# A two-layer hybrid trunk on one Trainium2 core: the first two expert tiles picked by 0/1 products, decayed keys as one exponential, and another order in the cross attention

## The chip, the core and the metric

The kernel runs on one core of a Trainium2 chip, in float32 throughout. A core has TensorE (PE: matrix products and transpositions, with a separate weight load, PEld), VectorE (DVE), ScalarE (ACT), GpSimd (POOL) and a queue that only starts transfers (SP). They run at the same time and wait for each other by semaphores. The metric is the device time of one execution in microseconds (us); lower is better.

## What is computed

Two layers over 512 tokens of width 1024. Cut to what matters here:

```
per layer:
  # 1a. gated linear recurrence, 4 heads, 128 channels (HGRN2)
  k      = (1 - lb) * sigmoid(-z)                      # z: the raw forget gate, per head
  log_f  = log(lb + (1 - lb) * sigmoid(z));  b = cumsum(log_f)
  scores[t, s] = sum_d q[t,d] * k[s,d] * exp(b[t,d] - b[s,d])     for s <= t
  # 1b. sparse attention over selected keys; both projected and added to x
  # 2. cross attention, 4 heads, into 256 memory tokens
  q = rms_norm(h @ w_q);  p = softmax(q k^T / sqrt(128));  x += (p v) @ w_o
  # 3. mixture of experts: best of 4 groups, best 2 of its 4 experts (16 experts in all)
  out[n] = sum over the 2 chosen experts e of gate[n,e] * swiglu_e(rms_norm(x)[n])
```

The sequence is 4 tiles of 128 tokens (`T = 4`); 1024 channels are 8 tiles of 128 (`K = 8`).

## The kernel before

Each engine has one program, written out by hand; it loops over the two layers. The order in which TensorE makes its products is one list, `PRODUCTS`; product number n goes to PSUM bank n mod 8, and an entry of the list may start only when the product eight places before it has been emptied by ScalarE or VectorE (`EMPTIED`). A wait for a product is a wait for its place in this list. Weights come by SP into a ring of four slots, each loaded again when TensorE has counted it used (`w_used`).

**The recurrence.** For each of 4 heads the decay is split into 7 levels (`HALVES` 64 to 1): within blocks of 2·half tokens, the later half's queries meet the earlier half's keys, both scaled relative to the block's middle. Per level n: VectorE makes `diff` (512 wide: `BB`, the running sum of log f, less its value at the block's middle) in `DE` or `EQ`; ScalarE takes two exponentials of it, 256 wide each (L1253 for the keys' half, L1254 for the queries'); GpSimd multiplies the key `KK` by the first (`kL`, L1454), VectorE the query `QQ` by the second (`qL`, L1778); TensorE makes four 128x128 products (L778), and VectorE copies them by mask into `SCT` (L1787). Beside each level TensorE makes a quarter of another product (`side_steps`, L759). At the end of a head VectorE makes the difference to the end of each tile (L1822), ScalarE takes three exponentials (L1267 to L1269; then `ends`), GpSimd multiplies (`XX`, L1460, `kd_ready`), TensorE transposes it (`kdT`) and makes the eighth product, the state's `dS` and the output `o`. VectorE has meanwhile subtracted the next head's logarithms (`log_decays`, L1751) and summed them (`sums`, four scans, L1757; they wait for `ends`, since they overwrite `BB`). `KK` itself is one VectorE operation (L1794) from `E1 = exp(-z)` and `S1 = 1/(1+E1)`, which ScalarE makes in `forget`.

**The cross attention.** For each tile t: the query product `qx` (16 records of TensorE, L615), ScalarE's copy and head norms (`head_tile`), VectorE's scaling (L1918, `qx_ready`), the transposition `qxT`, ScalarE's copy to `QT` (L1116), two logit products `lx` (L880), VectorE's maxima, ScalarE's exponentials, VectorE's normalisation, the transpositions `pxT` and VectorE's copies (L1938), the value product `px` and two output products `xx`. In TensorE's list `qx 1` stands ahead of `qxT 0` and `lx 0, 1`, then `qx 2`, `qxT 1`, `pxT 0, 1`, `lx 2, 3`, `px 0`, `qx 3`, `qxT 2`, and so on; ScalarE's order is `queries_x(1)` ahead of `queries_transposed(0)`.

**The experts.** After the last cross product VectorE works out, in some fifty small operations, which two experts each token takes, its rank among that expert's tokens (`rank`, L2017, from one small product of TensorE, L963 and L964), and from it the row of the expert buffer for each token (`slots`, L2033). GpSimd then scatters the 512 token rows (`XB` in `XC`) twice, by eight indirect transfers, to `expert_tokens` in HBM (L1470), waits for them, and loads the first four tiles of 128 rows back over `XB` (L1479). Tile q holds the tokens of expert q; there are 16, and more if an expert has over 128 tokens. For each tile TensorE makes eight transpositions of the rows (`tokens_transposed`, L994), VectorE scales them by the norm's gain (L2070), and TensorE makes `first_layer` (16 records, L615), the transposition of the hidden values (L1013) and `second_layer`. Later tiles are loaded one by one (L1491) when TensorE's products allow. SP loads each tile's weights.

Of the kernel before, what the change touches and what calls it, by code (L numbers as in the profile page):

```python
# [8 lines left out]
ALU = mybir.AluOpType  # L9
# [64 lines left out]
FILLS = TILES // FILL  # L74
MOE_UNITS = ["gu0", "gu1", "gu2", "dn0", "gu3", "dn1"]
# [68 lines left out]
def cross_products():  # L144

    def pair(name, t):
        return [(name, 2 * t), (name, 2 * t + 1)]

    def halves(name, t):
        return [(name, t, 0), (name, t, 1)]  # L150
    out = [("qx", 0)] + halves("hxT", T - 1) + [("qx", 1), ("qxT", 0)] + pair("lx", 0) + [("qx", 2), ("qxT", 1)]
    out += pair("pxT", 0) + pair("lx", 1) + [("px", 0), ("qx", 3), ("qxT", 2)]
    out += pair("pxT", 1) + pair("lx", 2) + [("px", 1)] + halves("xx", 0) + [("qxT", 3)]
    out += pair("pxT", 2) + pair("lx", 3) + [("px", 2)] + halves("xx", 1) + halves("hfT", 0)
    out += pair("pxT", 3) + halves("xx", 2) + [("px", 3)] + halves("hfT", 1) + halves("xx", 3)
    return out + halves("hfT", 2) + halves("hfT", 3) + [("rt",), ("rank",)]
# [46 lines left out]
ON_VECTOR = ("hT", "hxT", "hfT", "q", "lv", "dS", "lg", "pv", "xa", "xo", "pxT", "xx", "rt", "rank")  # L203
# [10 lines left out]
for h in range(1, HEADS):  # L214
    EMPTIED["dve"].remove(("q", h))
    EMPTIED["dve"].insert(EMPTIED["dve"].index(("dS", h - 1)) + 1, ("q", h))

# [23 lines left out]
    "forget", "queries",  # L241
# [10 lines left out]
    "slots_ready",  # L252
    "lb_ready", "levels_zero",
# [8 lines left out]
LATE_SIGNALS = ["slots_ready", "in_moe", "moe_loads", "moe_product", "silu", "moe_dve_emptied", "moe_act_emptied",  # L262
# [54 lines left out]
def hybrid_block(nc, x, mem, positions, w_in, b_wqb, b_wqidx, w_out, x_wq, x_wk, x_wv, x_wo,  # L317
                 w_re, w_gu, w_dn, colparams, rowparams, lb_raw, freqs, ident, masks, zeros, out):
    ctx = ExitStack()
    with ctx:  # L320
# [72 lines left out]
        one_lb = sb("one_lb", [HEADS])  # L393
# [10 lines left out]
        E1, L1, L2, S1 = (XC[:, 512 * n:512 * n + 512] for n in range(4))  # L404
# [10 lines left out]
        BB, KK, QQ, SCT, KDT, XX = (AB[:, 512 * n:512 * n + 512] for n in range(6))  # L415
# [33 lines left out]
        rn_o = take_small(T * HEADS).rearrange("p (t n) -> p t n", t=T)  # L449
        widx = take_small(T * IDX_HEADS).rearrange("p (t n) -> p t n", t=T)  # L450
# [18 lines left out]
        KIN = KIT.rearrange("p (t n) -> p t n", t=T)  # L469
        KI = SC[:, 0, 0:T * N_KI].rearrange("p (t n) -> p t n", t=T)  # L470
# [111 lines left out]
        def _(pe):  # L582
# [5 lines left out]
            with pe.Fori(0, DEPTH) as L:  # L588
# [176 lines left out]
                for h in range(HEADS):  # L765
                    for n in range(LEVELS + 1):
# [5 lines left out]
                        if n == LEVELS:  # L772
                            pe.wait_ge(sem["kd_ready"], h + 1)
# [96 lines left out]
                def queries_x(t):  # L870
                    emptied(pe, sem, "hxT", t, 1)
                    token_product(("qx", t), t, w, WIDTH)
# [46 lines left out]
                qx_transposes(0)  # L919
# [3 lines left out]
                qx_transposes(1)  # L923
                for t in range(T):
# [9 lines left out]
                    if t == 0:  # L934
                        queries_x(3)
                        used()
                        qx_transposes(2)
                    elif t < T - 1:
                        project_x(2 * t - 2)
                        project_x(2 * t - 1)  # L940
                        if t == 1:
                            qx_transposes(3)
                        else:
# [22 lines left out]
                for name in PRODUCTS[-BANKS:]:  # L966
# [3 lines left out]
                pe.wait_ge(sem["slots_ready"], 2)  # L970
                pe.sem_inc(sem["in_moe"], 1)
                more_turns = pe.value_load(table[0:1, TAB_TURNS:TAB_TURNS + 1], min_val=MOE_TURNS - 1,
                                           max_val=MOE_TURNS - 1 + MAX_EXTRA)
# [11 lines left out]
                def tokens_transposed(i, q, at):  # L985
                    pe.wait_ge(x_in[q % TURN], L * (MOE_TURNS * 16) + extra_before * 16 + i * 16 + (q // TURN + 1) * 16)
                    for n in range(2):
# [5 lines left out]
                        for k in range(4):  # L993
                            last = nc.tensor.transpose(bank[:, k * P:(k + 1) * P],  # L994
                                                       XB[:, q % TURN, (4 * n + k) * P:(4 * n + k + 1) * P], idn)
                        last.then_inc(made, 1)
# [34 lines left out]
                def tile(i, q, last=False):  # L1031
                    at = PER_TILE * q if q else 2
                    first_layer(i, q, at)
                    if not last:
                        tokens_transposed(i, q + 1, at + 1)
# [11 lines left out]
                tokens_transposed(0, 0, 0)  # L1047
                tile(0, 0)
                with pe.Fori(0, more_turns) as i:
# [11 lines left out]
        def _(act):  # L1061
# [22 lines left out]
            with act.Fori(0, DEPTH) as L:  # L1084
# [122 lines left out]
                act.wait_ge(sem["lb_ready"], 1)  # L1207

                def forget(h):
# [3 lines left out]
                    em.empty(nc.scalar.activation(E1, bank, ACT.Exp, scale=-1.0), "f", h)  # L1213
                    act.wait_ge(sem["act_emptied"], em.count)
                    own.done(nc.scalar.activation(L1, E1, ACT.Ln, bias=1.0))
                    own.done(nc.scalar.activation(L2, E1, ACT.Ln, bias=1.0, scale=lb[:, h:h + 1]))
                    own.need()
                    nc.scalar.activation(S1, L1, ACT.Exp, scale=-1.0).then_inc(sem["forget"], 1)
# [30 lines left out]
                for h in range(HEADS):  # L1249
                    for n, half in enumerate(HALVES):  # L1250
                        d = (DE, EQ)[n % 2].rearrange("p (b two i) -> p b two i", two=2, i=half)
                        act.wait_ge(sem["diff"], h * (LEVELS + 1) + n + 1)
                        own.done(nc.scalar.activation(d[:, :, 0, :], d[:, :, 0, :], ACT.Exp, scale=-1.0))  # L1253
                        nc.scalar.activation(d[:, :, 1, :], d[:, :, 1, :], ACT.Exp).then_inc(sem["decay"], 1)  # L1254
                        if h and n == 1:
# [8 lines left out]
                    act.wait_ge(sem["diff"], (h + 1) * (LEVELS + 1))  # L1264
                    act.wait_ge(sem["kL"], (h + 1) * LEVELS)
                    act.wait_ge(sem["qL"], (h + 1) * LEVELS)
                    own.done(nc.scalar.activation(DE, BB, ACT.Exp))  # L1267
                    own.done(nc.scalar.activation(e_end, BB.rearrange("p (t i) -> p t i", t=T)[:, :, P - 1], ACT.Exp))
                    nc.scalar.activation(EQ, EQ, ACT.Exp, scale=-1.0).then_inc(sem["ends"], 1)  # L1269
# [68 lines left out]
                queries_x(0)  # L1338
                queries_x(1)
                queries_transposed(0)  # L1340
                exponentials_x(0)
                exponentials_x(1)
                queries_x(2)
                queries_transposed(1)
                exponentials_x(2)
                exponentials_x(3)
                attended_x(0)
                queries_x(3)
                queries_transposed(2)
# [58 lines left out]
        def _(pool):  # L1408
# [22 lines left out]
            with pool.Fori(0, DEPTH) as L:  # L1431
# [9 lines left out]
                for h in range(HEADS):  # L1441
                    for n, half in enumerate(HALVES):
                        v = [a.rearrange("p (b two i) -> p b two i", two=2, i=half)[:, :, 0, :] for a in (KLS[n % 2], KK, (DE, EQ)[n % 2])]
                        pool.wait_ge(sem["decay"], h * LEVELS + n + 1)
                        pool.wait_ge(sem["b_ready"], h + 1)
                        if n >= 2:
                            pool.wait_ge(sem["product"], PRODUCTS.index(("lv", h, n - 2)) + 1)
                        elif h:
                            pool.wait_ge(sem["product"], PRODUCTS.index(("kdT", h - 1)) + 1)
                        if h * LEVELS + n:  # L1450
                            pool.wait_ge(sem["kL"], h * LEVELS + n)
                        else:
                            pool.wait_ge(sem["levels_zero"], 1)
                        nc.gpsimd.tensor_tensor(v[0], v[1], v[2], ALU.mult).then_inc(sem["kL"], 1)  # L1454
                    if h + 1 == HEADS:
                        gate(T - 2)
                    pool.wait_ge(sem["ends"], h + 1)
                    pool.wait_ge(sem["product"], PRODUCTS.index(("lv", h, LEVELS - 2)) + 1)
# [689 lines left out]
```

## Time and profile before

| | |
|---|---|
| median of 3 runs | 1534.87 us (1533.2 to 1535.02) |
| the profiled execution's own time | 1534.87 us |
| its span, first to last instruction | 1533.3 us |
| TensorE busy | 1360.1 us (89%) |
| VectorE, ScalarE, GpSimd busy | 705.4, 477.6, 147.6 us |
| mean granted clock of TensorE | 0.951 of full |

A row of the profile gives a start (us from the span's start) and a length or a sum; "L615" is line 615 of the kernel before, and many rows of TensorE carry the line of the helper that issues them. "[3.19 <-ACT QT L1116]" is time that the engine stood idle just before, and what ended it. The granted clock is 1.00 at 2.4 GHz and 0.50 at 1.2 GHz. Both layers show the same pattern, some 747.5 us apart (the first layer's head norms and experts repeat in the second).

### The profile page before, as it was taken

To read this page: it belongs to the slowest core of one execution; us is meant where nothing else is said; L and a number is where in the kernel's file an instruction comes from. 1 tells how busy PE (TensorE), PEld (TensorE's weight loads), DVE (VectorE), ACT (ScalarE), POOL (GpSimd) and SP (SyncE) were. 2 spreads that over 40 slices of the span, in tenths; PEclk is the share of its full clock that TensorE was granted. 3 is DMA by queue.
4 is the path that set the end of the run, shared out by engine and by line. 5 is a ranking of instruction groups with operands and counts; after the bars stand their busy time and mean duration, and the time that the engine had idled before them with its cause. 6 is when DMAs were issued, how large, how long until landed. Compare 5 with 4: busy or idle time off the path is not lost. (4 is left out here: it accounts for less than half of the span.)

```text
span 1533.3 us, 15275 instructions
## 1 busy us (share of the span) xinstructions
PE 1360.1 (89%) x4737; PEld 737.8 (48%) x4738; DVE 705.4 (46%) x1597; ACT 477.6 (31%) x1281; POOL 147.6 (10%) x191
## 2 busy tenths in 40 slices
PE   5999998998998929999799999998899894799992
PEld 2544545665545614444355444455564453344441
DVE  3263798976423321111134539989672244112112
ACT  4434714544223301111143345345431322011110
POOL 1100002220000020100020000122100001100002
PEclk9999999999999959999999999999999897799997
DMA  9771310004112156999762130100402024499975
GB/s 310 294 295 55 110 55 1 1 1 165 55 55 110 56 192 227 353 383 356 267 235 71 55 110 0 55 1 1 165 1 99 11 110 159 169 346 345 345 279 192
DMA packets 92920, 233.56 MB, mean 152 GB/s; under 512 B 8433, under 2 KB 11057, under 8 KB 92849
## 3 DMA queue, kind: packets, MB, share of 16 engines
q1 hardware_dynamic: 70688, 159.18, 28.7%
q0 software_dynamic: 18304, 67.15, 11.3%
q10 hardware_dynamic: 3856, 6.35, 1.3%
q8 instruction: 36, 0.59, 0.2%
q14 instruction: 36, 0.29, 0.1%
HBM read 188.62 MB, written 44.04 MB: 152 GB/s over the span
## 5 line engine op out<-in xcount | busy, mean ns | idle before, releaser
L615 PE MATMUL bank<-ring,HT 128*128 128x512 f32 (+1 forms) x1184 | 510.1, 585 | 11.2 <-DVE QT L2085 4.0
L615 PEld LDWEIGHTS bank<-ring,HT 128*128 128x128 f32 x1184 | 223.5, 193 | 261.5 <-issue 242.9
L2076 DVE TENSOR_TENSOR QT<-KT,bank 128x256 f32<-128x256 f32 x32 | 13.5, 421 | 236.9 <-ACT KT L1380 236.9
L615 PE MATMUL bank<-ring,XC 128*128 128x512 f32 x256 | 119.5, 607 | 0.9 <-issue 0.9
L615 PE MATMUL bank<-AR,QT 128*128 128x512 f32 x256 | 115.6, 594 | 1.6 <-DVE QT L2085 1.0
L1380 ACT ACTIVATE KT<-bank 128x256 f32<-128x256 f32 x32 | 12.3, 385 | 261.5 <-PE bank L615 261.5
L759 PE MATMUL bank<-HT,ring 128*128 128x512 f32 x192 | 91.4, 599 | 0.0
L994 PE MATMUL bank<-idn,XC 128*128 128x128 f32 x256 | 35.0, 282 | 46.3 <-DMA XC<-expert_tokens 46.3
L1388 ACT ACTIVATE HT<-bank 128x512 f32<-128x512 f32 x64 | 38.2, 597 | 105.6 <-PE bank L615 105.6
L615 PEld LDWEIGHTS bank<-AR,QT 128*128 128x128 f32 x256 | 46.1, 190 | 49.6 <-issue 48.1
L615 PEld LDWEIGHTS bank<-ring,XC 128*128 128x128 f32 x256 | 46.8, 195 | 45.3 <-issue 45.3
L994 PEld LDWEIGHTS bank<-idn,XC 128*128 128x128 f32 x256 | 31.2, 146 | 62.5 <-DMA XC<-expert_tokens 46.7
L1906 DVE TENSOR_TENSOR X<-X,bank 128x512 f32<-128x512 f32 x32 | 22.0, 687 | 85.4 <-PE bank L615 85.4
L1787 DVE COPY_PREDICATED AR<-mask,bank 128x512 f32<-128x512 uint8 x64 | 46.6, 728 | 26.5 <-PE bank L778 26.4
L1115 ACT ACTIVATE AR<-bank 128x512 f32<-128x512 f32 x44 | 26.2, 596 | 103.9 <-PE bank L615 73.3
L2070 DVE TENSOR_TENSOR HT<-bank,cols 128x512 f32<-128x512 f32 x64 | 41.2, 682 | 34.5 <-PE bank L994 34.5
L615 PE MATMUL bank<-ring,KT 128*128 128x512 f32 x128 | 56.4, 593 | 0.0
L1611 DVE TENSOR_TENSOR HT<-bank,cols 128x512 f32<-128x512 f32 x48 | 30.7, 684 | 53.7 <-PE bank L622 53.7
L1470 POOL DMA_INDIRECT expert_tokens<-XC,slots x16 | 15.6, 976 | 405.5 <-DVEq L2034 401.3
L1677 DVE SCALAR_TENSOR_TENSOR TOK<-TOK,small,rows 128x128 f32<-128x128 f32 x64 | 18.2, 347 | 77.9 <-ACT small L1100 77.9
L1726 DVE MATCH_REPLACE8 SC<-small,SC 128x256 f32<-128x256 f32 (+2 forms) x96 | 51.2, 540 | 0.0
L1197 ACT ACTIVATE AR<-bank 128x256 f32<-128x256 f32 (+2 forms) x96 | 44.5, 496 | 18.9 <-PE bank L726 15.9
(276 smaller groups left out, 1980.0 us busy)
## 6 DMA issues: line engine op xcount, KB each, us to landing
ring<-in_w_gu SPq DMA_DIRECT2D x32, 2048.0 KB, 12.4
AR<-in_w_dn SPq DMA_DIRECT2D x32, 1024.0 KB, 14.7
ring<-in_w_in SPq DMA_DIRECT2D x12, 2048.0 KB, 9.2
XC<-expert_tokens POOLq DMA_DIRECT2D x32, 512.0 KB, 7.5
expert_outputs<-HT POOLq DMA_DIRECT2D x32, 512.0 KB, 6.5
expert_tokens<-SC POOLq DMA_DIRECT2D x6, 2048.0 KB, 23.1
ring<-in_w_out SPq DMA_DIRECT2D x4, 2048.0 KB, 7.9
ring<-in_x_wk SPq DMA_DIRECT2D x2, 2048.0 KB, 10.7
```

Of the source, the lines that this page charges most:

```text
L615: last = nc.tensor.matmul(bank, a, b, start=n == 0, stop=n == len(pairs) - 1)
L759: nc.tensor.matmul(banks[n % BANKS], a, b, start=k == 0, stop=k == K - 1)
L994: last = nc.tensor.transpose(bank[:, k * P:(k + 1) * P], XB[:, q % TURN, (4 * n + k) * P:(4 * n + k + 1) * P], idn)
L1115: ins = nc.scalar.activation(dst, bank, ACT.Copy) if scale is None else \
L1197: em.empty(nc.scalar.activation(RELU[:, n % N_RELU, 0:(t + 1) * P], bank[:, 0:(t + 1) * P], ACT.Relu), "si", t, h)
L1388: nc.scalar.activation(YB[:, q % 2, n * 512:(n + 1) * 512], banks[(at + n) % BANKS], ACT.Copy)\
L1611: em.empty(nc.vector.tensor_tensor(HT[:, 4 * n:4 * n + 4, t * P:(t + 1) * P], bank, each(cols[:, gain + 4 * n:gain + 4 * n + 4], P), ALU.m ...
L1677: own.done(nc.vector.scalar_tensor_tensor(v, v, rn_h[:, s, h:h + 1], rows[:, gain:gain + DH], ALU.mult, ALU.mult))
L1726: step_of[t] = own.done(nc.vector.match_replace(sc, top8[:, t - 1, :], sc, TAKEN))
L1787: em.empty(nc.vector.copy_predicated(out4, over(mask[:, n, :], T), bank), "lv", h, n)
L1906: em.empty(nc.vector.tensor_tensor(X[:, t, s], X[:, t, s], em.take(key, t, n), ALU.add), key, t, n)
L2070: tt(XT[:, q % 2, 4 * n:4 * n + 4, :], bank, each(gain, P), ALU.mult)\
```

## The change

Three parts.

*Keys.* The logarithm of the key is added to the exponent. ScalarE makes `c_lb = ln(1 - lb)` once per layer; VectorE makes `E1 = z + ln(1 + exp(-z))` (the forget bank plus `L1`; it now empties that bank) and `BK = BB + E1`. `diff` takes its keys' half from `BK` and its queries' half from `BB`, in one operation with a four-level access pattern; ScalarE's exponential with `c_lb` as bias gives the level's decayed key directly (`kL`) and, at the head's end, `XX`. GpSimd keeps only the gates. `S1`, `one_lb` and VectorE's product for `KK` are gone; ScalarE makes `KK` by one exponential (`keys`, after level 2). `kL` of level n waits on ScalarE's queue for product `lv n-2`, as GpSimd's did.

*Cross attention.* The transposition `qxT t-1` is put between the fourth and the fifth of the eight steps of `qx t` (two banks open), and the list, ScalarE's and VectorE's orders follow; VectorE scales the next queries between the maxima and the normalisation of a tile; one `qxT` goes between two output products.

*Expert tiles.* Rows of tiles 0 and 1 come from `XB` on the chip: `MARKS[token, slot]` is 1 where the token's rank in expert q equals the slot, and TensorE multiplies `XB` by it (4 token tiles accumulated, 8 channel tiles), which gives the transposed tile at once. Scatter and loads stay for the others.

```diff
-                pe.wait_ge(sem["slots_ready"], 2)
+                pe.wait_ge(sem["rows_scaled"], T)
                 pe.sem_inc(sem["in_moe"], 1)
-                more_turns = pe.value_load(...)
...
+                def tokens_marked(q, at):
+                    pe.wait_ge(sem["marks_ready"], q + 1)
+                    for n in range(2):
+                        bank = banks[(at + n) % BANKS]
+                        for k in range(4):
+                            last = group(bank[:, k * P:(k + 1) * P],
+                                         [(XB[:, t, (4 * n + k) * P:(4 * n + k + 1) * P], MARKS[:, q, t, :])
+                                          for t in range(T)])
+                        last.then_inc(made, 1)
...
                     first_layer(i, q, at)
-                    if not last:
+                    if q == 0:
+                        tokens_marked(1, at + 1)
+                    elif not last:
                         tokens_transposed(i, q + 1, at + 1)
                     unit_used(i, at + 1)
...
-                tokens_transposed(0, 0, 0)
+                tokens_marked(0, 0)
                 tile(0, 0)
+                pe.wait_ge(sem["slots_ready"], 2)
+                more_turns = pe.value_load(...)
...
# GpSimd
                 pool.wait_ge(scattered, L * (ACTIVE * T * 16) + ACTIVE * T * 16)
+                pool.wait_ge(sem["moe_product"], 5)
-                for q in range(TURN):
+                for q in range(MARKED_TILES, TURN):
                     pool.dma_start(XB[:, q, :], XG[q * P:(q + 1) * P, :]).then_inc(x_in[q], 16)
...
# VectorE, behind the rank
+                do(nc.vector.scalar_tensor_tensor(chosen_rank, chosen, -float(MARK), rank, ALU.mult, ALU.add))
+                def marks(q):
+                    tt(MARKS[:, q], over(ranks, T), each(chosen_rank[:, :, q], P), ALU.is_equal)\
+                        .then_inc(sem["marks_ready"], 1)
+                marks(0)
...                                   # slots, then the first entries of the table, then:
+                tokens(0, 0, 0)
+                marks(1)
...                                   # the rest of the table, the gates, slots_ready 2
# ScalarE, a level
-                        own.done(nc.scalar.activation(d[:, :, 0, :], d[:, :, 0, :], ACT.Exp, scale=-1.0))
                         nc.scalar.activation(d[:, :, 1, :], d[:, :, 1, :], ACT.Exp).then_inc(sem["decay"], 1)
+                        nc.scalar.activation(k[:, :, 0, :], d[:, :, 0, :], ACT.Exp, scale=-1.0,
+                                             bias=c_lb[:, h:h + 1]).then_inc(sem["kL"], 1)
...
# TensorE, cross attention
+                    turned, bank = open_bank("qxT", t - 1), open_bank("qx", t)
+                    for k in range(K):
+                        if k == K // 2:
+                            pe.wait_ge(sem["qx_ready"], t)
+                            for h in range(HEADS):
+                                last = nc.tensor.transpose(turned[:, h * P:(h + 1) * P],
+                                                           TOK[:, (t - 1) % 2, h * P:(h + 1) * P], idn)
+                            close(last)
+                        last = nc.tensor.matmul(bank, HT[:, k, t * P:(t + 1) * P], w[:, k, :], ...)
+                    close(last)
```

## Rows read from the trace of the kernel before

**Rows 1.** TensorE's waits, both layers together: us in total, times, longest.

```profile
PE bank L994 <- DMA XC<-expert_tokens: 46.3, 2, 23.2
PE bank L880 <- ACT QT L1116: 14.6, 6, 3.2
PE bank L778 <- DVE CB L1778: 10.2, 8, 2.9
PE bank L622 <- POOL AR L1460: 2.8, 6, 0.5
```

**Rows 2.** Windows of TensorE, cross attention of both layers: length, busy, granted clock (PEclk).

```profile
453.20:459.60 6.40, 6.34 (x12) 0.51 0.00 0
468.80:473.20 4.40, 4.39 (x17) 0.61 0.02 4
1200.80:1207.20 6.40, 6.38 (x12) 0.52 0.00 0
```

**Rows 3.** Timeline, cross attention, first layer: start, length, idle before.

```profile
444.92 0.69 DVE L1918 TENSOR_TENSOR TOK<-TOK,small 128x512 f32<-128x512 f32 x1 [1.26 <-ACT small L1100]
...
453.26 3.78 PE L880 MATMUL bank<-KXT,QT 128*128 128x256 f32 x8 [3.19 <-ACT QT L1116]
...
468.81 2.92 PE L880 MATMUL bank<-KXT,QT 128*128 128x256 f32 x8 [2.31 <-ACT QT L1116]
...
474.08 7.03 PE L615 MATMUL bank<-ring,HT 128*128 128x512 f32 x16
...
486.57 1.95 PE L615 MATMUL bank<-CB,VX 128*128 128x128 f32 x16
```

**Rows 4.** Timeline, entrance to the experts, first layer.

```profile
542.23 0.22 DVE L2017 TENSOR_TENSOR SC<-SC,bank 128x64 f32<-128x64 f32 x1
...
546.25 1.09 POOL L1470 DMA_INDIRECT expert_tokens<-XC,slots  x1 [200.67 <-DVEq L2034]
...
564.46 1.97 PE L994 MATMUL bank<-idn,XC 128*128 128x128 f32 x8 [23.23 <-DMA XC<-expert_tokens]
...
567.31 9.49 PE L615 MATMUL bank<-ring,HT 128*128 128x512 f32 x16 [0.88 <-DVE HT L2070]
...
576.64 1.04 PE L994 MATMUL bank<-idn,XC 128*128 128x128 f32 x8
...
579.02 7.13 PE L615 MATMUL bank<-ring,HT 128*128 128x512 f32 x16 [0.85 <-DVE HT L2070]
```

**Rows 5.** Windows of TensorE, entrance to the experts: length, busy, granted clock.

```profile
564.40:572.20 7.80, 6.86 (x14) 0.50 0.43 166
```

**Rows 6.** Groups by form: total busy, mean ns of one.

```profile
L1932 DVE TENSOR_TENSOR CB<-CB,small 128x512 f32<-128x512 f32 x16 | 11.1, 692 | 0.5
L1216 ACT ACTIVATE XC<-XC,lb 128x512 f32<-128x512 f32 x8 | 5.7, 707 | 0.0
L1215 ACT ACTIVATE XC<-XC 128x512 f32<-128x512 f32 x8 | 5.0, 631 | 0.3
```

**Rows 7.** Timeline, the recurrence's second head and the start of its third, first layer.

```profile
279.46 0.41 DVE L1778 TENSOR_TENSOR AR<-AR,CB 128x256 f32<-128x256 f32 x1
...
286.41 2.38 DVE L1757 TENSOR_TENSOR_SCAN AR<-ones,XC 128x128 f32<-128x128 f32 x4
...
287.93 0.66 PE L622 MATMUL bank<-idn,AR 128*128 128x128 f32 x4 [0.47 <-POOL AR L1460]
...
289.52 0.73 DVE L1787 COPY_PREDICATED AR<-mask,bank 128x512 f32<-128x512 uint8 x1 [0.73 <-PE bank L778]
...
294.49 0.95 DVE L1778 TENSOR_TENSOR CB<-AR,CB 128x256 f32<-128x256 f32 x1
...
295.50 0.71 PE L778 MATMUL bank<-CB 128*128 128x128 f32 x4 [0.74 <-DVE CB L1778]
```

**Rows 8.** One head of the recurrence, start of level product to the next head's: length, busy of PE, PEld, DVE, ACT, POOL.

```profile
266.30:292.87 26.57, 24.57 (x122) 15.90 (x121) 23.73 (x47) 13.51 (x36) 7.42 (x8) 1.00 0.00 1
```

**Rows 9.** Loads of token tiles at L1491, from issue to landing.

```profile
DMA to landing us min/median/max: 4.5/8.1/10.4
```

## What the change was predicted to do

> **What bounds the kernel now.** TensorE is busy in 89% of the span, so the question for each part is whether it shortens TensorE's own path: a gap of TensorE, or work at the lower clock. I read its waits first [rows 1]. The largest is 46.3 us in two waits, one a layer, on the rows that come back from the expert buffer; then 14.6 us in six waits for the cross attention's transposed queries; then 10.2 us in eight waits for the recurrence's level queries; and 2.8 us for GpSimd's end-of-head product. Next the granted clock. Behind the gaps of the cross attention TensorE works at half clock for 6.4 us and then for part of 4.4 us (mean 0.61), in both layers alike [rows 2]; behind the gap at the experts it works at 0.50 for 7.8 us [rows 5]. Then the timelines, to see what is late next when one of these waits goes.
>
> **Cross attention.** The six waits are 14.6 us [rows 1], so 7.3 us a layer; two of the three stand at 453.26 (3.19 us) and 468.81 (2.31 us) [rows 3]. Clock: 6.4 us at 0.51 cost 3.1 us, 4.4 us at 0.61 cost 1.7 us [rows 2]. Together 12.1 us a layer are there to be had. Does the new order take them? The transposition of tile 0's queries now stands after half of `qx 1`. A whole `qx` is 7.0 us [rows 3], a half 3.4. The queries are scaled at 444.92 + 0.69 = 445.6 [rows 3], 3.0 us after `qx 1` starts (442.6, counted back from 453.26 by the gap, the transposition and the product, 3.2 + 0.4 + 7.0), so they are ready as the half ends; ScalarE's copy to `QT` then lies beside the second half, and the logits follow at once. For tiles 1 to 3 the head norms and the scaling want some 4 us after `qx t-1` ends; ahead of the transposition there are two logit products (1.8 us) and half a `qx` (3.4 us), for tiles 2 and 3 more. VectorE has two more maxima (0.7 us each) ahead of that scaling; it is still done over 1 us before its turn. What is late next: `px 0` waits for VectorE's copies of the transposed probabilities, which end about 0.6 us ahead of it. With no gap there is nothing behind which the clock fell here. I take 12.1 us a layer, **24.2 us**. Bounds: at the low end one in two of the waits stays (12 us), at the high end 24.2.
>
> **Entrance to the experts.** Before, from the rank (542.23 + 0.22 = 542.45) to the start of the second tile's `first_layer` (579.02) it is 36.6 us [rows 4]. The new path over the same stretch:
>
> - VectorE: `chosen_rank` 0.3 us (as L2017, 0.22, and a wait), `marks(0)` 128x512 at 0.69 [rows 6], the hand-over 0.1: 1.1 us.
> - `tokens_marked(0)`: 32 products of 128x128 in two records each, 64 records. The value product of the cross attention is the same form: 16 records in 1.95 us [rows 3], one each 0.11. So 7.0 us at full clock, where eight transpositions took 1.04 at full clock and 1.97 at half [rows 4].
> - Clock: TensorE has stood still and starts at 0.50. After the three gaps above full clock came back 6.4, 4.4 and 7.8 us after work resumed [rows 2, 5]; with 5.6 us the loss is 2.8 (bounds 2.2 and 3.9).
> - the hand-over through VectorE 0.9 [rows 4], `first_layer` 7.0 instead of 9.49 [rows 3, 4].
> - `tokens_marked(1)` 7.0 instead of 1.04.
> - from its end to the next `first_layer` 1.35, as now (577.68 to 579.02) [rows 4], and 0.4 for the register load of `more_turns`, which was hidden in the long wait and now stands between the first and the second tile; no row prices it alone (bounds 0 and 1.0).
>
> The sum is 1.1 + 7.0 + 2.8 + 0.9 + 7.0 + 7.0 + 1.35 + 0.4 = 27.6 us, so 9.0 us a layer, **18.0 us**. So the 23 us wait is not all won: some 14 us of it is spent on 112 more records and on the clock.
>
> What lies beside it. VectorE's `slots` come about 1 us later (0.3 + 0.7), so the first scatter moves from 546.25 to 547.3 [rows 4], and the eight end near 557.5. VectorE then waits for the first marked tile before the rest of the table and `slots_ready` 2, near 557; ScalarE's table load and GpSimd's register load wait for that and end ahead of `first_layer`'s end (near 561). GpSimd's loads of tiles 2 and 3 now wait for `tokens_marked(1)`, since they overwrite `XB`: issue near 569, landing 4.5 to 10.4 us later [rows 9]. Tile 2 is wanted after the second `first_layer`, 7 us plus 1.35 after that product: at the median 8.1 it just arrives, at 10.4 TensorE waits 2 us. I count 0, bounds 0 and 2.5 a layer. Queued behind on GpSimd are the semaphore clears and the load for the next turn, not wanted for tens of microseconds; SP's next weights wait for `unit_used`, now behind the marked tile instead of 1 us behind the product, with two tiles to spare. The added `ranks` scan stands in VectorE's wait for the router.
>
> **Recurrence.** ScalarE's work in a level is the same two exponentials; GpSimd's product goes, and with it a hand-over. But inside a head TensorE paces the levels: of 26.57 us a head it works 24.57, VectorE 23.73, ScalarE 13.51 [rows 8]. So only the edges count. *Start of the first head*: gap 2.9 us; without GpSimd's multiply and with VectorE's product free of it (0.95 at 294.49 beside GpSimd's, 0.41 at 279.46 alone [rows 7]) about 0.9 comes back. *End of a head*: the 0.47 us before the transposition goes, since ScalarE makes `XX` while TensorE is still busy. But VectorE is the later one there: it gains `E1 = z + L1` (0.69) ahead of the last `diff`, and `BK` (0.69 and a wait) behind the scans, against `KK`'s 0.75 saved after the head. At 286.41 the scans start as soon as `ends` allows, end at 288.8, and VectorE has 0.73 us idle before the last masked copy at 289.52 [rows 7]. Now `diff`, hence `ends`, is 0.7 later, with a dearer exponential 0.8 to 0.9, and `BK` takes the idle time and more: the copy starts about 1.0 us later, and the output product and the next head's first product with it. At the next head's start `KK` (0.75) and GpSimd's part go, and the 0.74 wait at 295.50 [rows 7] closes: net 0.3 us later per head. Three such edges, 0.9; the first head gives 0.9 back; **0 us** a layer. Bounds: all of the 2.9 and of three times 0.47 + 0.74 comes back (6.5 a layer, 13 in all), or three edges cost 1.0 each and the start gives nothing (6 in all). GpSimd's product there has no nearer row than these.
>
> One rule speaks against this part. An exponential with `lb` as a per-partition operand took 0.707 us, the same without it 0.631 [rows 6]; each of the 64 rewritten exponentials carries such a bias. The Trainium skill ("ScalarE: Activation LUTs", section "What ACT_TABLE_LOAD costs") says each such pointer operand adds about 93 ns. By the row 64 of them are 4.9 us of ScalarE's time, by the rule 6.0 us, had it no cover; ScalarE's 13.51 of 26.57 us is the cover, and only the eight at the heads' ends show, within the 0.8 to 0.9 above.
>
> **Sum.** 24.2 + 18.0 + 0 = 42.2 us. The profiled execution took 1534.87 us (span 1533.3), the median of the runs itself; so 1534.9 - 42.2 = 1492.7, rounded to **1492.5 us**.
>
> **Rivals.**
>
> 1. *As above*: 24 us from the cross attention, 16 to 20 from the experts, the recurrence within 4: 1487 to 1499. Chance 0.60.
> 2. *The recurrence gains too.* VectorE's level product takes 0.95 us beside GpSimd's multiply at 294.49 [rows 7]; if VectorE runs ahead without such company, the edges close, up to 13 us: 1480 to 1486. Against it: the added VectorE work stands in the very place where it is last. Chance 0.15. The Trainium skill ("GPSIMD Engine Reference", section "Key points") says that GpSimd shares its SBUF interfaces with VectorE and contends with instructions of two SBUF inputs; by that rule the sum would be this rival's.
> 3. *The cross attention keeps half of its loss*, because ScalarE or VectorE is late at the new place and the clock falls behind the shorter gap: plus 12, 1500 to 1507. For it: the first transposition has no slack, and a gap of 2.3 us was enough for a fall. Chance 0.12.
> 4. *The marked tiles are dearer*: TensorE waits for tile 2 in both layers (2.5 each) and the clock stays low as long as after the long gap (1.1 each), the register load costs 1 us: plus 8, 1500. Chance 0.10, within the range.
> 5. *Slower than before*: ScalarE, which now also waits in its own queue for product `lv n-2` before each `kL`, becomes the pace of the levels. A level takes 2.6 us of TensorE; the 56 levels must each grow by 42/56 = 0.75 us for the gains to be gone. ScalarE works half of a head [rows 8] and `lv n-2` is done a level earlier, so chance 0.02. Above 1538.
> 6. *The change does not do what it says* (one of the two larger parts gives nothing by a wait that takes its place): 1511 to 1517. Chance 0.01.
>
> **How the numbers follow.** Time 1492.5. Cases 1 and 4 and half of 2 and 3 make 0.8; the range 1483 to 1502 holds them. No change within 0.2% (3 us), which is about what a measurement of this kernel can tell from none, has no case of its own: 0.01. Faster by more 0.97, slower by more 0.02.
>
> **What the changed profile would show.** The wait on `XC` from `expert_tokens` gone, TensorE starting 64 records about 1.1 us after the rank, the first few us of them at 0.50, and the second `first_layer` about 27.6 us after it. No gap over 0.5 us and PEclk 1.00 from `qx 1` to the router. A head of the recurrence at 26.6 to 26.9 us, with the wait before the transposition gone and a longer one before the output product. Wrong if a new wait stands before the tile 2 transpositions, before `qxT 0`, or before each level product.

## The result, and the profile after

The kernel after takes 1479.74 us (median of 4 runs, 1477.76 to 1482.13), the one before, run beside it, 1534.03 us (4 runs, 1530.42 to 1535.02): a ratio of 0.9651, with a 95% interval of 0.9628 to 0.9674. It gained 54 us where 42 were forecast, and the time lies 3.3 us below the range. The rows that follow are of a profiled execution with a span of 1480.6 us.

TensorE's waits in the kernel after, as in [rows 1] (total, times, longest):

```profile
PE bank L983 <- DVE SC L2046: 11.2, 2, 5.6
PE bank L813 <- DVE ST L1877: 4.8, 8, 0.6
PE bank L787 <- DVE CB L1819: 4.5, 2, 2.3
PE bank L623 <- DVE KT L2061: 4.5, 2, 2.3
PE bank L808 <- DVE AR L1828: 3.1, 8, 0.4
```

The three largest rows of [rows 1] are gone: no wait on `expert_tokens`, none on `QT`, and of the eight waits for level queries only the two at the layers' starts. Longer is the wait of the output product behind VectorE's last masked copy: 3.1 us in eight waits (L808), where it was 1.6 in eight (L799).

The clock and the work in the stretches of [rows 2, 5, 8], in this order: two of the cross attention, TensorE's restart in the experts and what follows, one head, and last the attention's output transpositions. Columns: length; busy PE, PEld, DVE, ACT, POOL; granted clock.

```profile
443.00:449.40 6.40, 6.40 (x23) 3.87 (x22) 1.36 (x3) 2.75 (x9) 0.00 (x0) 1.00 0.00 0
458.00:462.40 4.40, 4.40 (x25) 3.24 (x24) 3.74 (x9) 3.35 (x15) 0.00 (x0) 1.00 0.02 4
527.50:532.10 4.60, 4.51 (x21) 4.51 (x22) 3.18 (x16) 0.00 (x0) 0.87 (x1) 0.50 0.27 112
532.10:537.10 5.00, 5.00 (x45) 4.87 (x44) 0.69 (x1) 0.00 (x0) 3.78 (x5) 0.99 0.78 311
266.53:291.65 25.12, 24.08 (x122) 15.98 (x121) 22.18 (x48) 14.22 (x36) 0.00 (x0) 1.00 0.00 1
346.80:353.60 6.80, 5.98 (x17) 3.57 (x16) 2.05 (x9) 3.42 (x9) 0.00 (x0) 0.50 1.02 384
```

A head is 25.12 us where it was 26.57. Its end and the start of its first level product, the entrance to the experts and the new place of the first transposition, on the timeline, against [rows 3, 4, 7]:

```profile
267.67 0.42 DVE L1819 TENSOR_TENSOR CB<-AR,CB 128x256 f32<-128x256 f32 x1
...
286.31 1.37 DVE L1794 TENSOR_TENSOR_SCAN AR<-ones,XC 128x128 f32<-128x128 f32 x4 [0.37 <-ACT small L1323]
286.52 0.60 PE L630 MATMUL bank<-idn,AR 128*128 128x128 f32 x4
...
287.71 0.69 DVE L1797 TENSOR_TENSOR AR<-AR,XC 128x512 f32<-128x512 f32 x1
...
288.32 0.72 DVE L1828 COPY_PREDICATED AR<-mask,bank 128x512 f32<-128x512 uint8 x1
...
289.19 1.13 PE L808 MATMUL bank<-AR 128*128 128x128 f32 x8 [0.44 <-DVE AR L1828]
...
443.07 0.60 PE L890 MATMUL bank<-idn,TOK 128*128 128x128 f32 x4
443.51 3.60 PE L893 MATMUL bank<-ring,HT 128*128 128x512 f32 x8
446.94 1.89 PE L903 MATMUL bank<-KXT,QT 128*128 128x256 f32 x8
...
526.33 0.22 DVE L2055 TENSOR_TENSOR SC<-SC,bank 128x64 f32<-128x64 f32 x1
...
526.84 0.69 DVE L2061 TENSOR_TENSOR KT<-JUNK 128x512 f32<-128x512 f32 x1
...
527.59 9.58 PE L623 MATMUL bank<-KT,XC 128*128 128x128 f32 x64 [2.26 <-DVE KT L2061]
...
531.23 1.09 POOL L1504 DMA_INDIRECT expert_tokens<-XC,slots  x1 [189.32 <-issue]
...
538.04 7.11 PE L623 MATMUL bank<-ring,HT 128*128 128x512 f32 x16 [0.88 <-DVE HT L2088]
...
544.98 7.31 PE L623 MATMUL bank<-KT,XC 128*128 128x128 f32 x64
...
553.16 1.12 PE L623 MATMUL bank<-ring,HT 128*128 128x512 f32 x2 [0.65 <-DVE HT L2088]
```

The four scans take 1.37 us; in [rows 7] they took 2.38. That row is the centre of what follows. L1797 is the new `BK`, and the last masked copy (L1828) follows it at once. From the two traces, stage by stage and per layer: recurrence -4.3 us, attention between it and the cross attention +0.7, cross attention -13.0, from the rank product to the first hidden transposition -9.7. With +0.7 us ahead of the first recurrence and -1.1 ahead of the second this is the 52.7 us of span within a few tenths.

### The profile page after: what moved, and what is told of

Same layout as the page of the kernel before. It is cut to its first block, busy times and chain, and to the rows that moved or that the text cites. A ratio compares the mean times of both kernels' runs of the same rounds, so it can differ in the third digit from the quotient of the medians.

```text
span 1480.6 us, 15563 instructions
## 1 busy us (share of the span) xinstructions
PE 1370.9 (93%) x4961; PEld 762.0 (51%) x4962; DVE 694.4 (47%) x1611; ACT 483.5 (33%) x1283; POOL 87.8 (6%) x123
## 4 chain that ended last, share of the span: by engine, by line
PE 88%; DVE 5%; issue 3%; ACT 2%; DMA 1%; POOL 0%; DVEq 0%; POOLq 0%; SPq 0%; ACTq 0%
PE bank L623 61%; PE bank L767 6%; PE bank L630 4%; PE bank L787 3%; PE bank L734 3%; PE bank L893 3%; PE bank L656 2%; PE bank L1014 2%; PE bank L823 1%; PE bank L731 1%; PE bank L903 1%; DVE AR L1828 1%; PE bank L813 0%; PE bank L1045 0%; ACT JUNK L1131 0%
## 5 line engine op out<-in xcount | busy, mean ns | idle before, releaser
L623 PE MATMUL bank<-ring,HT 128*128 128x512 f32 (+1 forms) x1088 | 460.5, 578 | 10.8 <-DVE QT L2131 3.9
L623 PEld LDWEIGHTS bank<-ring,HT 128*128 128x128 f32 x1088 | 202.8, 190 | 235.2 <-issue 217.1
L1828 DVE COPY_PREDICATED AR<-mask,bank 128x512 f32<-128x512 uint8 x64 | 46.6, 729 | 28.6 <-PE bank L787 28.3
L1234 ACT ACTIVATE AR<-bank 128x256 f32<-128x256 f32 (+2 forms) x96 | 44.4, 496 | 18.9 <-PE bank L734 15.9
L2131 DVE COPY QT<-bank 128x256 f32<-128x256 f32 x32 | 13.6, 424 | 76.5 <-PE bank L1045 76.5
L1758 DVE MAX8 small<-SC 128x8 f32<-128x256 f32 (+2 forms) x96 | 48.5, 544 | 0.1
L767 PEld LDWEIGHTS bank<-HT,ring 128*128 128x128 f32 x192 | 33.5, 194 | 24.4 <-issue 24.4
```

What stands on the lines that cost most here:

```text
L623: last = nc.tensor.matmul(bank, a, b, start=n == 0, stop=n == len(pairs) - 1)
L767: nc.tensor.matmul(banks[n % BANKS], a, b, start=k == 0, stop=k == K - 1)
L1234: em.empty(nc.scalar.activation(RELU[:, n % N_RELU, 0:(t + 1) * P], bank[:, 0:(t + 1) * P], ACT.Relu), "si", t, h)
L1758: step_of[t] = own.done(nc.vector.max(top8[:, t - 1, :], sc))
L1828: em.empty(nc.vector.copy_predicated(out4, over(mask[:, n, :], T), bank), "lv", h, n)
```

## The experiments

Each ratio is against the kernel before, run on the same chip in turn with it; the interval is 95%.

**The three parts, each by itself.** The edit is the diff of the change, cut to one part. The keys alone:

> The kernel before with the key part of the change alone. By the prediction on record it gives nothing (0, bounds 13 us faster to 6 slower): the four scans at a head's end still take 2.38 us, the last masked copy comes 1.0 us later and a head stays at 26.6 to 26.9 us. Theory now, from the changed kernel's profile: VectorE all but stands still while GpSimd works on two SBUF operands; with GpSimd's products gone the four scans take 1.37 us and the level query product 0.42, a head takes 25.1 us. Then the part alone is 8 to 10 us faster than before, as the stage's two 5.0 us in the changed kernel's trace say.

Measured: 1517.3 us (1513.34 to 1518.25), 0.9868 (0.9849 to 0.9888): 18.9 us by the medians, about twice the 8 to 10 expected. A head is 25.12 us, as in the whole change, so the 1.45 us a head belong to this part and to nothing around it. The recurrence gives 8.7 us (4.4 and 4.3) of the 16.6 by which the span fell, and that is what was expected. Another 6.5 us lie in the cross attention, whose code is untouched here. It has the same gaps of 3.18, 2.31 and 1.82 us ahead of its logits, yet it spends 8.6 us of a layer at half clock in place of 15.2: less behind the first gap, and none behind the second.

```profile
449.70:456.10 6.40, 6.38 (x16) 4.03 (x17) 3.39 (x9) 2.04 (x8) 0.00 (x0) 0.75 0.00 0
463.70:468.10 4.40, 4.36 (x26) 3.79 (x27) 3.99 (x11) 2.23 (x9) 0.00 (x0) 1.00 0.02 4
```

These stretches of the keys alone begin where the two of [rows 2] begin, at the end of the gap; there the clock was 0.51 and 0.61.

> The kernel before with the cross attention's order alone. Prediction on record: 24.2 us faster (12.1 a layer: 7.3 of gaps, 4.8 of clock). The changed kernel's trace has the stage 13.0 us a layer shorter; if the parts do not lean on each other, 24 to 26 us faster. Rival: part of it is lent by the other parts, then under 20.

Measured: 1508.55 us (1506.92 to 1509.12), 0.9821 (0.9805 to 0.9838): 27.6 us by the medians, above the 24 to 26 expected. Of the 27.9 us by which the span fell, 25.0 lie in the cross attention, and 1.7 in the first layer's recurrence, which the edit doesn't touch. In the trace no gap over 0.5 us is left in the cross attention, and the clock doesn't fall until the router.

> The kernel before with the marked expert tiles alone. Prediction on record: 18.0 us faster. The changed kernel's trace gives 9.9 us a layer from the router's end to the second first_layer: 19 to 20 us faster. Rival: the time depends on when the clock comes back after work resumes (4.6 us there), so 16 to 20.

Measured: 1516.65 us (1516.43 to 1516.94), 0.9873 (0.9857 to 0.989). The stretch from the rank product to the first hidden transposition falls from 37.6 and 37.5 us to 27.9 in both layers, as in the whole change.

Against the medians of before beside them the three gains are 18.9, 27.6 and 19.5 us, 66 together, and the whole change has 54: they don't add.

> The changed kernel without its key part: the recurrence as before, cross attention and marked tiles changed. The recurrence takes 4.3 us a layer more (8.6 in all) whatever the rest does, heads at 26.57. The parts alone save 19, 28 and 20 us, 66 in sum, against 55 together; in keys_alone 6.5 us of the 19 came from the cross attention, whose gaps were the same but behind which TensorE was at half clock for 8.6 us instead of 15.2. If that is the overlap, it is not there here, where the cross attention has no gaps: 8 to 12 us slower than the changed kernel, 1488 to 1492. Rival (the key part is worth its 19 us here too): 1499.

Measured: the change without its keys takes 1490.93 us (1487.22 to 1492.43), 0.971 (0.9681 to 0.9739), 45 us under before. So the keys are worth 9 us on top of the others, by the ratios, and 19 alone, where the cross attention's clock gains too, which the new order gains anyway. That this makes up the whole difference is not shown.

**Whose time was the scans' 2.38 us?** In [rows 7] GpSimd's `XX` product runs beside the scans. First the kernel before with this one product moved to VectorE, ahead of the scans:

```diff
 # GpSimd, end of a head
-                    nc.gpsimd.tensor_tensor(XX, KK, EQ, ALU.mult).then_inc(sem["kd_ready"], 1)
 # VectorE, behind the wait for ends
+                    dve.wait_ge(sem["product"], PRODUCTS.index(("lv", h, LEVELS - 2)) + 1)
+                    dve.wait_ge(sem["kL"], (h + 1) * LEVELS)
+                    nc.vector.tensor_tensor(XX, KK, EQ, ALU.mult).then_inc(sem["kd_ready"], 1)
```

> The kernel before, with only GpSimd's 512-wide end-of-head product (XX) made by VectorE just ahead of the scans; all level products stay on GpSimd. Same arithmetic. If GpSimd's product is what stretches the scans, they fall from 2.38 us to about 1.4, VectorE has done both (0.69 + 1.4) earlier than the scans alone before, TensorE's 0.47 us wait ahead of the transposition goes: 0.3 to 0.6 us a head, 2 to 4 us in all. If the scans' 2.38 us are their own length, they end 0.7 us later, the last masked copy is no earlier than before, and the time is the same or up to 1 us longer.

Measured: 1526.18 us (1524.0 to 1527.25), 0.9934 (0.9916 to 0.9952). More work for VectorE, and a head fell from 26.57 to 25.88 us:

```profile
286.00 0.67 DVE L1826 TENSOR_TENSOR AR<-AR,CB 128x512 f32<-128x512 f32 x1
286.60 1.36 DVE L1752 TENSOR_TENSOR_SCAN AR<-ones,XC 128x128 f32<-128x128 f32 x4
```

VectorE does the product in 0.67 us and the scans in 1.36, together less than the scans alone took beside GpSimd. The head is 0.69 us shorter because the product is ready sooner, after 0.67 us of VectorE in place of 1.44 of GpSimd: TensorE's 0.47 us wait ahead of the transposition [rows 7] is gone, and all behind it moves up. The shorter scans let that happen but don't show their own worth here. The last masked copy still waits for TensorE, 0.47 us where it was 0.73 [rows 7]:

```profile
288.42 0.73 DVE L1782 COPY_PREDICATED AR<-mask,bank 128x512 f32<-128x512 uint8 x1 [0.47 <-PE bank L778]
```

At 2.38 us the scans would have ended at 288.98 and held this copy up by about 0.6 us (an estimate from these rows). The other 0.76 us to the 25.12 of the keys isn't reached here, and the 0.74 us wait ahead of the next head's first level product stands as before. So at a head's start a part of the gain is not the scans'.

The total of this run shows less than its heads do. Of the 9.4 us by which the span fell the recurrence gave 4.6 (2 to 4 were expected); the rest lies in stages that the edit doesn't touch. The first layer's cross attention, from its first logits to the rank product, fell from 86.9 to 83.6 us, as it did with the keys alone, while the second layer's rose to 89.1: there the clock fell inside the router, whose second product took 6.86 us in place of 3.75, although TensorE had not stood idle for more than 0.3 us ahead of it.

Then the other way round: the kernel after with an idle GpSimd product put beside the scans of the first three heads of a layer, its result never read:

```diff
+                for h in range(HEADS - 1):
+                    pool.wait_ge(sem["ends"], h + 1)
+                    if h:
+                        own.need()
+                    own.done(nc.gpsimd.tensor_tensor(pad.rearrange("p (n s) -> p n s", n=4), over(idn, 4), over(idn, 4), ALU.mult))
```

> The changed kernel, and GpSimd makes a 512-wide product of two SBUF operands into a scratch tile nobody reads when a head's ends are ready (three a layer, when VectorE's scans start). Contention theory: the four scans go from 1.37 to about 2.4 us, the last masked copy and the output product come 1.0 us later, a head takes 26.1 us instead of 25.1, about 6 us in all. Rival (the shorter scans have another cause): scans and head unchanged.

Measured: 1487.83 us (1481.85 to 1489.68), 0.9684 (0.9651 to 0.9718), 8.1 us above the kernel after by the medians, 5.1 by the ratios, 5.0 by the profiled executions. The six edges of 0.80 us are 4.8; the clock differs too, at places that the edit doesn't touch, and nets to little in this trace.

```profile
287.41 2.17 DVE L1801 TENSOR_TENSOR_SCAN AR<-ones,XC 128x128 f32<-128x128 f32 x4 [0.37 <-ACT small L1324]
287.45 1.21 POOL L1501 TENSOR_TENSOR TOK<-idn 128x512 f32<-128x512 f32 x1 [24.71 <-ACT small L1324]
...
291.08 1.13 PE L809 MATMUL bank<-AR 128*128 128x128 f32 x8 [1.24 <-DVE AR L1835]
```

The scans are 0.80 us longer beside a product of 1.21 us, TensorE's wait ahead of the output product grows from 0.44 to 1.24 us, by the same 0.80, and the head from 25.12 to 25.92. So this much of the shorter head is the scans' own length: in the kernel after, unlike the one before, nothing but VectorE holds the last masked copy up. Is it GpSimd's activity as such? The same place with three memsets of the same width instead of the product:

> The same as fill_ends, but GpSimd makes three memsets of 512 elements in place of the product, so it writes to SBUF and reads nothing. If any work of GpSimd on SBUF holds VectorE up, the scans lengthen by about 1 us here too. If it is the reading of operands, they stay at about 1.4 us and the head at 25.1.

```profile
286.06 1.37 DVE L1803 TENSOR_TENSOR_SCAN AR<-ones,XC 128x128 f32<-128x128 f32 x4 [0.36 <-ACT small L1324]
286.13 1.69 POOL L1502 MEMSET TOK<- 128x512 f32 x3 [23.49 <-ACT small L1324]
```

Measured: 1480.98 us (1479.72 to 1481.74), 0.9644 (0.9621 to 0.9667): nothing. And beside every level, a product 256 wide each, where GpSimd's `kL` stood:

> The changed kernel, and GpSimd makes a 256-wide product of two SBUF operands into a scratch tile nobody reads after each level's decay (28 a layer), as the kernel before did with the keys. Contention theory: VectorE's level query product or the next difference takes 0.3 to 0.6 us more. TensorE paces the levels, so a head grows only at its start, by up to 0.5 us: 0 to 4 us in all. If the levels' GpSimd work mattered as much as the ends', a head would be back at 26 us.

Measured: 1481.12 us (1476.51 to 1481.71), 0.9639 (0.9611 to 0.9668), heads 25.12 us:

```profile
L1827 DVE TENSOR_TENSOR CB<-AR,CB 128x256 f32<-128x256 f32 x32 | 18.2, 570 | 3.5 <-ACT CB L1298 3.0
L1827 DVE TENSOR_TENSOR AR<-AR,CB 128x256 f32<-128x256 f32 x24 | 13.3, 553 | 0.0
```

In the kernel after these two groups are 513 and 417 ns, so VectorE's level products are longer beside GpSimd's here too, but inside a head TensorE paces, and it costs nothing. What is exposed is the end of a head, and the first level product of a layer, as told below.

**What the low clock costs now.** In the kernel after, 8.0 us of each layer's entrance to the experts and 10.2 us of its attention pass at half clock, behind gaps of TensorE (5.62 and 2.26 us, and 2.84 us). Idle products, results never read, that fill first the gaps at the experts:

```diff
                 bank = open_bank("rank")
+                group(bank, [(HT[:, k, 0:P], HT[:, k, :]) for k in range(6)])
                 pe.wait_ge(sem["chosen"], 1)
...
+                emptied(pe, sem, "rt")
+                group(banks[PRODUCTS.index(("rt",)) % BANKS], [(HT[:, k, 0:P], HT[:, k, :]) for k in range(2)])
```

> The kernel after, with idle TensorE products of six operand pairs (HT against HT, 128 rows, 512 columns, results never read) issued in the router's gap just ahead of the wait for the chosen experts, and two more behind the rank product. In the kernel after, 8.0 us of each layer's stretch from the rank product to the first hidden transposes pass at half clock. Theory A, that these are the price of TensorE standing idle in the router: with the gap filled, the clock is full when the products by marks begin, that stretch falls from 27.9 us by 2 to 4 us in each layer and the kernel gains 4 to 7 us, to 1473 to 1477 us. Rival, that the low clock there comes from elsewhere, or that the idle products hold the rank product back by as much as they give: within 2 us of the kernel after, 1478 to 1482 us.

Measured: 1475.82 us (1471.39 to 1477.76), 0.9606 (0.9581 to 0.9631), 3.9 us under the kernel after by the medians, 4 being the low end of what was expected, and 6.9 by the ratios. The stretch falls from 27.9 to 25.2 us with no half clock in it, but the one ahead of it, to the rank product, grows by 1.1 us. VectorE has the chosen experts ready at 523.2 and the rank product starts at 524.11, behind the idle products: they hold it back by some 0.9 us. The 64 records:

```profile
526.92 7.41 PE L623 MATMUL bank<-KT,XC 128*128 128x128 f32 x64 [0.48 <-DVE KT L2064]
```

9.58 us became 7.41. Then also three idle products ahead of the first output transpositions and two ahead of a layer's first levels:

> The same, with three idle products ahead of the first output transposes at the end of the recurrence (the 2.84 us gap behind which 10.2 us pass at half clock in the attention of the kernel after) and two ahead of the first level products of a layer. Theory A, that the half clock behind the 2.84 us gap is what made the attention stretch 0.7 us longer than before: the stretch from the recurrence to cross attention falls from 105.2 us by 2 to 5 us in each layer, to 100 to 103 us, and the kernel stands 4 to 10 us below the one that fills the router's gap alone. Rival, that TensorE there is limited by what feeds it and not by its clock: no more than 1 us in each layer.

Measured: 1473.74 us (1471.14 to 1478.19), 0.9603 (0.9579 to 0.9627). The attention did what was expected, 105.2 to 102.1 us in both layers with no half clock. Yet the total is only 2.1 us under the kernel that fills the experts' gap, less than a measurement of this kernel can tell from none. In the second layer the clock fell at another place, inside the router, where TensorE had not stood idle for more than 0.3 us:

```profile
1217.20:1222.20 5.00, 5.00 (x40) 4.40 (x39) 0.69 (x1) 2.70 (x5) 0.00 (x0) 1.00 0.12 32
1222.80:1232.80 10.00, 10.00 (x43) 8.97 (x42) 3.90 (x13) 0.00 (x0) 0.00 (x0) 0.50 0.47 177
```

```profile
1218.18 3.65 PE L623 MATMUL bank<-wr_sb,HT 128*128 128x20 f32 x32
1221.67 2.79 PE L630 MATMUL bank<-idn,X 128*128 128x128 f32 x16
```

What it did just before was the first half of the router's product, 20 columns wide, and transpositions. The stretch from the first logits to the rank product took 83.0 us in place of 78.5 in the first layer, and these 4.5 us are most of what is missing. So this theory holds for the stretch and fails for the sum. That the filled gap moved a fall from one place to the other is not shown: the run with VectorE's `XX` has the same fall in the same place, with no idle product anywhere. Of the two kernels, the intervals against before are 0.9581 to 0.9631 and 0.9579 to 0.9627, and that of the kernel after is 0.9628 to 0.9674: the second lies just below it, the first touches it, and which of them is better stays open.

## Why the prediction was wrong

*Cross attention, 24.2 forecast, 26.0 measured.* Right in mechanism: all six waits went, none took their place, the clock stayed at 1.00. TensorE's idle time in the first layer's stretch fell from 7.7 to 0.4 us (7.3 of the 7.3 forecast), and half-clock time by 10.2 us, 5.1 of price against 4.8; about 0.6 us a layer stays unassigned. The claim that half a `qx` covers the scaling held: from 439.64 to 443.07 it is 3.43 us, 3.4 forecast, and the logits follow at once. Rival 3 fell.

*Entrance to the experts, 18.0 forecast, 20.0 measured.* From the rank (526.33 + 0.22) to the second `first_layer` (553.16) it is 26.6 us, forecast 27.6. By terms: VectorE's 1.04 for 1.1; the first 64 records with the clock's price 9.58 for 9.8, full clock coming back after 4.6 us and not 5.6; the hand-over 0.88; `first_layer` 6.9; the second 64 records 7.31 for 7.0. The mis-sized term is the last, 1.35 and 0.4 for the turn to the next product and the register load: 0.9 in all. The first scatter came 4.7 us after the rank, 0.9 later than before (1.0 forecast). No wait stands before tile 2, so rival 4 fell.

*Recurrence, 0 forecast, 8.6 us measured (4.3 a layer: three edges of 1.45).* This is the step that failed. The prediction wrote: "At 286.41 the scans start as soon as `ends` allows, end at 288.8", and took these 2.38 us as the scans' own length. They were the length beside GpSimd's 1.44 us product, which the change removes. Without it the scans take 1.37 us, in three kernels (1.36, 1.37, 1.37), and 2.17 when a product is put back.

An edge was forecast at 0.3 us of loss and gave 1.45, a difference of 1.75. The scans are 1.0 of it. Counted from the start of the last quarter product ahead of the transposition (285.58 before, 284.81 after), the last masked copy came 0.43 us earlier, where 1.0 later was forecast; with scans of 2.38 us it would have come 0.6 later (an estimate). That estimate differs from the forecast by another 0.4: `ends` and the scans came 0.67 us later and not 0.8 to 0.9, and `BK` just filled VectorE's 0.73 us of idle time. The last 0.3 lies at the next head's start, where the 0.74 us wait and a little more came back, 1.0 in all. So without the misread scans the forecast would have been some 6 us nearer in the two layers, and not exact. What the prediction said of the order holds: VectorE is the later one, and the wait ahead of the output product came, 0.44 us.

The same misreading stood one line away: the level product at 0.95 beside GpSimd and 0.41 alone [rows 7] was read, and counted for the first head only. There, outside the 8.6 us, 0.6 came back of 0.9 (the gap went from 2.90 to 2.26 us), since another product of GpSimd, for the gates, stays beside it:

```profile
239.75 1.27 POOL L1493 TENSOR_TENSOR XC<-XC,TOK 128x512 f32<-128x512 f32 x1 [5.24 <-ACT TOK L1284]
240.01 1.28 DVE L1819 TENSOR_TENSOR CB<-AR,CB 128x256 f32<-128x256 f32 x1 [1.49 <-ACT CB L1297]
```

At 1.28 us against 0.42 this level product lost some 0.9 us, and TensorE waited for it. No run moves the gate product, so what that would give is not shown.

Rival 5 fell: ScalarE works 14.22 of 25.12 us, and no level waits for it.

The mechanism was rival 2, at 0.15. Its time (1480 to 1486) came to within 0.3 us, partly by luck: 8.6 us from the recurrence lead to about 1484, and the other two steps gave 3.8 more. The argument against it, that the added VectorE work stands where VectorE is last, was true and too small: VectorE does get there last, but with less to do. The Trainium skill ("GPSIMD Engine Reference", section "Key points") names contention of GpSimd with VectorE instructions of two SBUF inputs. The trace agrees: the scans read `ones` and the logarithms, both in SBUF; they went from 1.37 to 2.17 us beside a product, and stayed at 1.37 beside memsets, which read nothing.

*What no step had.* The price of the clock is not a property of a gap. In the kernel before itself, the two layers have the same 2.90 us gap ahead of their first level product, and behind it the clock was 0.55 in the first and 1.00 in the second (columns as in [rows 2]):

```profile
240.70:244.10 3.40, 3.39 (x11) 0.55 0.00 0
990.00:993.40 3.40, 3.40 (x19) 1.00 0.00 0
```

What decides it stays open. The sum subtracted each clock loss where the profile of before showed it; the three parts alone gave 66 us and together 54. The attention's +0.7 us a layer is of this kind: the 2.84 us gap ahead of the output transpositions is the same in both kernels, and 6.8 us at half clock behind it became 10.2; the last of the windows of the kernel after, above, lies in it.

*The exponentials' operand.* The dearer exponentials had their cover, as the prediction said. Their size, in groups of the kernel after without and with `c_lb`:

```profile
L1297 ACT ACTIVATE CB<-CB 128x256 f32<-128x256 f32 x56 | 23.2, 415 | 14.4 <-DVE CB L1811 14.4
L1304 ACT ACTIVATE CB<-CB,small 128x256 f32<-128x256 f32 x32 | 16.2, 508 | 6.8 <-PE bank L787 6.8
```

That is 93 ns, where the row of before gave 76. By the figure of the Trainium skill ("ScalarE: Activation LUTs", section "What ACT_TABLE_LOAD costs"), about 93 ns, the trace agrees.

Errors by step: 1.8 us in the cross attention, 2.0 at the experts and 8.6 in the recurrence, less about 1.9 elsewhere, of which 1.4 in the attention: 10.5 us of span. With the recurrence at 0 the time would have been near 1488, inside the range; the change without its keys took 1490.93.

## What to carry to other kernels

Before a duration from the trace goes into a sum, look at what ran beside it: if the change takes the neighbour away, the duration is the neighbour's too, and a second row of the same instruction with another length is the warning. Moving elementwise work off GpSimd can pay even if VectorE or ScalarE gets more to do, where VectorE's two-operand instructions stand on the critical path. Compare a TensorE clock loss between layers and runs before counting it: here the same gap had it in one and not in another, and the sum of the gains of the three parts overstated what they give together.

## What was not expected of the hardware

- Four VectorE scans of 128x128 take 1.36 to 1.37 us alone, 2.17 us beside a GpSimd product of 1.21 us, 2.38 us beside one of 1.44 us, and 1.37 us beside 1.69 us of GpSimd memsets. The scans lost 0.80 and 1.0 us, two thirds of the length of the product beside them.
- Behind the same 2.31 us gap TensorE's clock fell in one kernel (0.61 [rows 2]) and not in another (1.00), and behind a 2.90 us gap in one layer (0.55) and not in the other (1.00) of the same execution.
- It fell to 0.50 without idle time over 0.3 us ahead of it, behind products of 20 columns and transpositions, in two kernels.
- A product by 0/1 marks of 128x128 costs 7.31 us for 64 records at full clock, 0.114 us a record.
